# A fused gate/up stage: twelve seven-product column pairs in place of fourteen, and activations scaled in one VectorE pass

## The edit

PLAN has, behind the four front pairs, "SSN" six times in place of "SSSSN" twice and "SSSN" twice: 12 S pairs and 6 N pairs in place of 14 and 4. `xs` is made by VectorE alone, in eight steps of 128x512 that multiply by gain and `inv` at once; before, ScalarE multiplied by the gain and VectorE by `inv` in four steps of 128x1024. In the front, ScalarE takes the root ahead of splitting weight tile 1, does all of `scaled_high` and `front_silu(1)` ahead of splitting tile 3, and VectorE evacuates pair 1 ahead of the first two differences. The product "a22" goes to another half bank, and the two waits on `combined` (1 ahead of "a22", 3 ahead of "s4") become one wait for 4 ahead of "a22".

```diff
--- before.py
+++ after.py
@@ -54,7 +54,7 @@
 
 
 FRONT = 4
-PLAN = "N" * FRONT + "SSSSN" * 2 + "SSSN" * 2
+PLAN = "N" * FRONT + "SSN" * 6
 NAMES = {"S": ("a11", "s3", "s2", "s1", "a12", "a22", "s4"), "N": ("g0", "g1", "u0", "u1")}
 OPERANDS = [(p, name) for p in range(FRONT, FC) for name in NAMES[PLAN[p]]]
 OPERAND = {o: i for i, o in enumerate(OPERANDS)}
@@ -1043,12 +1043,12 @@
 
             def scaled_high(i):
 
-                act.wait_ge(n.x_ready, DC + i + 1)
+                act.wait_ge(n.x_ready, DC + 2 * i + 2)
                 act.activation(xs_hi[:, 2 * i:2 * i + 2, :], xs[:, 2 * i:2 * i + 2, :], ACT.Copy).then_inc(n.xg_hi, 1)
 
             def t_high(i):
 
-                act.wait_ge(n.x_ready, DC + DC // 2 + i + 1)
+                act.wait_ge(n.x_ready, 2 * DC + i + 1)
                 source = xs[:, CHUNKS[(0, 0, 1, 1)[i]], TOKENS[(0, 1, 1, 0)[i]]]
                 act.activation(t_hi[:, i], source, ACT.Copy).then_inc(n.xg_hi, 1)
 
@@ -1096,18 +1096,15 @@
                 act.activation(act_hi[:, d % ACT_RING, :], acts[:, d, :], ACT.Copy).then_inc(act_hi_done, 1)
 
             split_tile("ffn_up", 0, 0)
-            for k in range(DC):
-                act.activation(xs[:, k, :], x[:, k, :], ACT.Copy, scale=col("ffn_norm", k)).then_inc(n.xg_hi, 1)
+            norm_root(norm["ffn"])
             split_tile("ffn_up", 0, 1)
-            norm_root(norm["ffn"])
             front_silu(0)
             split_tile("ffn_up", 0, 2)
-            scaled_high(0)
+            for i in range(DC // 2):
+                scaled_high(i)
+            front_silu(1)
             split_tile("ffn_up", 0, 3)
-            for i in range(1, DC // 2):
-                scaled_high(i)
             split_tile("ffn_up", 0, 4)
-            front_silu(1)
             for i in range(len(T_NAMES)):
                 t_high(i)
             front_silu(2)
@@ -1682,23 +1679,21 @@
                 dve.wait_ge(gate_silu, p + 1)
                 dve.tensor_tensor(acts[:, p, :], acts[:, p, :], front_gated[:, p % 2, :], ALU.mult).then_inc(act_ready, 1)
 
-            def scaled(i):
-
-                c = xs[:, 2 * i:2 * i + 2, :]
-                dve.wait_ge(n.xg_hi, n.chunks + DC + 2 * i + 2)
-                dve.tensor_tensor(c, c, inv[:].unsqueeze(1).to_broadcast([P, 2, S]), ALU.mult).then_inc(n.x_ready, 1)
+            def scaled(k):
+
+                dve.scalar_tensor_tensor(xs[:, k, :], x[:, k, :], col("ffn_norm", k), inv[:], ALU.mult, ALU.mult).then_inc(n.x_ready, 1)
 
             def scaled_low(i):
 
                 c = slice(2 * i, 2 * i + 2)
-                dve.wait_ge(n.xg_hi, n.chunks + 2 * DC + i + 1)
+                dve.wait_ge(n.xg_hi, n.chunks + DC + i + 1)
                 dve.tensor_tensor(xs_lo[:, c, :], xs[:, c, :], plain(xs_hi[:, c, :]), ALU.subtract).then_inc(n.xg_lo, 1)
 
             b11, b12, b21, b22 = (xs[:, c, t] for c in CHUNKS for t in TOKENS)
 
             def t_low(i):
 
-                dve.wait_ge(n.xg_hi, n.chunks + 2 * DC + DC // 2 + i + 1)
+                dve.wait_ge(n.xg_hi, n.chunks + DC + DC // 2 + i + 1)
                 dve.tensor_tensor(t_lo[:, i], (b11, b12, b22, b21)[i], plain(t_hi[:, i]), ALU.subtract).then_inc(n.xg_lo, 1)
 
             def low(p, name):
@@ -1756,29 +1751,28 @@
 
             def combine_up(p):
 
-                combine(p, "a22", acts[:, p, TOKENS[0]], pair_banks(p)[0][:, TOKENS[0]], u3_sum)
+                combine(p, "a22", acts[:, p, TOKENS[0]], pair_banks(p)[1][:, TOKENS[1]], u3_sum)
 
             def combine_gate(p):
 
                 combine(p, "s4", gated[:, p % 2, TOKENS[1]], pair_banks(p)[2][:, TOKENS[1]], v_sum)
 
-            T_READY = DC + DC // 2
             front_evacuate(0)
-            for i in range(DC // 2):
-                scaled(i)
+            for c in range(DC):
+                scaled(c)
             front_gate(0)
             for i in range(DC // 2):
                 scaled_low(i)
+            front_evacuate(1)
             dve.wait_ge(n.xg_lo, n.chunks + DC + DC // 2)
-            dve.wait_ge(n.x_ready, T_READY)
+            dve.wait_ge(n.x_ready, 2 * DC)
             dve.tensor_tensor(b11, b12, b11, ALU.subtract).then_inc(n.x_ready, 1)
             dve.tensor_tensor(b12, b22, b12, ALU.subtract).then_inc(n.x_ready, 1)
-            front_evacuate(1)
-            dve.wait_ge(n.x_ready, T_READY + 2)
+            front_gate(1)
+            dve.wait_ge(n.x_ready, 2 * DC + 2)
             dve.tensor_tensor(b22, b22, b11, ALU.subtract).then_inc(n.x_ready, 1)
             t_low(0)
-            front_gate(1)
-            dve.wait_ge(n.x_ready, T_READY + 3)
+            dve.wait_ge(n.x_ready, 2 * DC + 3)
             dve.tensor_tensor(b21, b21, b22, ALU.subtract).then_inc(n.x_ready, 1)
             for i in range(1, len(T_NAMES)):
                 t_low(i)
@@ -2336,9 +2330,8 @@
                 half_product(banks[0][:, second], p, "s2", *t_split("t2"), True, True)
                 half_product(banks[2][:, first], p, "s1", *t_split("t1"), True, True)
                 half_product(banks[3][:, first], p, "a12", *scaled_part(1, 0), True, True)
-                pe.wait_ge(combined, COMBINED * i + 1)
-                half_product(banks[0][:, first], p, "a22", *t_split("t4"), True, True)
-                pe.wait_ge(combined, COMBINED * i + 3)
+                pe.wait_ge(combined, COMBINED * i + 4)
+                half_product(banks[1][:, second], p, "a22", *t_split("t4"), True, True)
                 half_product(banks[2][:, second], p, "s4", *scaled_part(1, 1), True, True)
 
             def eight_products(p):
```

## What the kernel has to compute

```python
xn = rms_norm(x, ffn_norm_g[l])                       # x * rsqrt(mean(x*x) + eps) * g
gate, up = jnp.split(xn @ w_gate_up[l], 2, axis=-1)   # 1024 x (2 * 2816)
x = x + (jax.nn.silu(gate) * up) @ w_down[l]
```

## The kernel as it stood

| | before |
|---|---|
| time, median of 3 runs | 1323.34 us (1323.09 to 1323.75) |
| time of the profiled execution | 1323.34 us |
| its span in the profile | 1321.6 us |
| PE busy | 1301.8 us (98%) |
| DVE busy | 820.4 us (62%) |
| ACT busy | 583.9 us (44%) |
| POOL busy | 460.4 us (35%) |
| chain that ended last | PE 90%, DVE 5%, ACT 2% |

### One profiled run, no edit

How to read it: one execution, slowest core, us unless ns; L and a number is a source line. 1 busy time by engine, 2 the same in 40 slices (tenths; PEclk the granted TensorE clock), 3 DMA queues, 4 the chain that set the end, 5 groups by cost and what they waited for, 6 DMA issues and landing times.

```text
span 1321.6 us, 17655 instructions
## 1 busy us (share of the span) xinstructions
PE 1301.8 (98%) x6670; PEld 1091.3 (83%) x6670; DVE 820.4 (62%) x1269; ACT 583.9 (44%) x1012; POOL 460.4 (35%) x210
## 2 busy tenths in 40 slices
PE   8999999999999999999999999999998999999998
PEld 6888888888778888888888888897778999998886
DVE  7998728233382366565524655577889888774443
ACT  5223323223243565666733345676644443433223
POOL 2455444444444444334444341343330000014441
PEclk9999999999999999999999999999999999999999
DMA  4333323223722422225232364433322323223321
GB/s 162 94 95 120 111 85 103 91 91 133 246 80 80 143 80 65 81 80 192 99 111 95 96 193 127 113 113 128 96 64 96 115 89 118 96 96 96 112 90 70
DMA packets 43260, 143.55 MB, mean 109 GB/s; under 512 B 6032, under 2 KB 6032, under 8 KB 42416
## 3 DMA queue, kind: packets, MB, share of 16 engines
q1 hardware_dynamic: 39376, 129.88, 31.3%
q10 hardware_dynamic: 3808, 12.64, 2.6%
HBM read 121.46 MB, written 10.49 MB: 100 GB/s over the span
## 4 chain that ended last, share of the span: by engine, by line
PE 90%; DVE 5%; ACT 2%; issue 1%; DMA 1%; POOL 0%; SPq 0%; DVEq 0%; ACTq 0%
PE bank L1881 29%; PE bank L1883 28%; PE bank L1882 28%; PE bank L2051 2%; PE bank L2040 1%; PE bank L2041 1%; DVE xs L1689 1%; PE bank L1905 1%; DMA x<-x_in 1%; DVE xs L1695 0%; DVE pool_sqsum L1188 0%; ACT w_hi L686 0%; PE bank L2196 0%; PE bank L2197 0%; DVE zv L1589 0%
## 5 line engine op out<-in xcount | busy, mean ns | idle before, releaser
L618 POOL TENSOR_TENSOR w_lo<-raw,w_hi 128x1024 fp32r<-128x1024 f32 (+1 forms) x148 | 366.1, 2477 | 556.5 <-ACT w_hi L686 556.4
L686 ACT ACTIVATE w_hi<-raw 128x1024 fp32r<-128x1024 f32 x149 | 156.3, 1054 | 233.5 <-PE bank L1883 186.0
L663 POOL TENSOR_TENSOR w_lo<-raw,w_hi 128x1024 fp32r<-128x1024 f32 x22 | 53.5, 2438 | 262.9 <-ACT w_hi L1090 262.9
L1881 PE MATMUL bank<-y_hi,w_hi 128*128 128x512 f32 x256 | 101.5, 396 | 0.0
L1882 PE MATMUL bank<-y_lo,w_hi 128*128 128x512 f32 x256 | 101.3, 396 | 0.0
L1883 PE MATMUL bank<-y_hi,w_lo 128*128 128x512 f32 x256 | 101.2, 395 | 0.0
L1881 PE MATMUL bank<-pool_xg,w_hi 128*128 128x512 f32 x248 | 98.4, 397 | 0.0
L1882 PE MATMUL bank<-pool_xg,w_hi 128*128 128x512 f32 x248 | 98.1, 396 | 0.0
L1883 PE MATMUL bank<-pool_xg,w_lo 128*128 128x512 f32 x248 | 98.1, 395 | 0.0
L1847 DVE TENSOR_TENSOR act<-acts,act 128x512 fp32r<-128x512 f32 x22 | 55.1, 2511 | 58.3 <-ACT act L1096 58.3
L1203 DVE TENSOR_TENSOR x<-bank,x 128x512 f32<-128x512 f32 x16 | 11.1, 692 | 118.4 <-PE bank L1883 115.0
(11 more groups left out here) (419 smaller groups left out, 3665.8 us busy)
## 6 DMA issues: line engine op xcount, KB each, us to landing
raw<-stream SPq DMA_DIRECT2D x187, 512.0 KB, 3.5
raw_x<-stream SPq DMA_DIRECT2D x18, 512.0 KB, 4.2
spill<-x ACTq DMA_DIRECT2D x2, 2048.0 KB, 7.5
xg_spill<-mla_xg ACTq DMA_DIRECT2D x2, 2048.0 KB, 11.9
rope_q<-turned_hl SPq DMA_DIRECT2D x64, 64.0 KB, 2.1
zx<-xg_spill SPq DMA_DIRECT2D x2, 1536.0 KB, 9.4
stacked<-fq SPq DMA_DIRECT2D x24, 128.0 KB
stacked<-fk SPq DMA_DIRECT2D x24, 128.0 KB
```

Of the source, the lines that this page charges most:

```text
L618: pool.tensor_tensor(w_lo[:, j % RING, 0:width], raw[:, j % RAW, 0:width], plain(w_hi[:, j % RING, 0:width]), ALU.subtract).then_inc(tile_ ...
L663: pool.tensor_tensor(w_lo[:, s, 0:D], raw[:, d % RAW, 0:D], plain(w_hi[:, s, 0:D]), ALU.subtract).then_inc(tile_lo, 1)
L686: act.activation(w_hi[:, t % RING, 0:width], raw[:, t % RAW, 0:width], ACT.Copy).then_inc(tile_hi, 1)
L1881: pe.matmul(target, a_hi, b_hi, start=start, stop=False)
```

## Measured

Slower: a run takes 0.56% more time than it did.

The kernel after takes 1331.09 us (median of 5 runs, 1330.19 to 1333.20), beside 1323.75 us (5 runs, 1323.09 to 1325.09) for the kernel before. The ratio is 1.0056, with a 95% interval of 1.0042 to 1.0069: slower by 7.3 us. The profiled execution took 1330.17 us, its span is 1328.5 us, 6.9 us more than before.

The account below looks back on a forecast made before the run. TensorE was taken to set the pace where the change acts, except at two stops. Pairs +2.5, second stop +2.9, short waits saved -1.2 gave +4.2 us: 1327.5 us, range 1322.0 to 1330.5.

Parts of the forecast that it names:

- the second stop of TensorE: TensorE's 3.68 us wait in the first S pair, behind a front copy; forecast to end about 2.9 us later.
- the first stop: TensorE's 3.08 us wait in the front, behind VectorE's evacuation of pair 1; forecast not to go.
- the plan's share of the forecast loss: Stretch of pairs: two S pairs turned into N add about 2.5 us, less most of 1.3 us of waits.
- the tile is ready near 987 us: Front: tile 3, split behind pair 1's evacuation and silu, ready near 987 us, where TensorE resumed at 986.30.
- The price of tile 1: Front: tile 1's high part waits for the root and falls on VectorE's scalings, plus 2.2 us.
- The fused scaling: VectorE in the front: eight fused steps in place of four add about 0.7 us.
- short waits: TensorE's other waits in the S stretch, some 1.3 us; the looser plan can save most of that.
- The strongest other way: Front: fused scalings at full speed beside GpSimd, pair 1 evacuated in time, both stops shrink: about 1318 us; faster, chance 0.14.

Follow-up runs that it names:

- both kernels that had this gap: Splits of tiles 3 and 4 late on the kernel before, 1323.36 us; VectorE's order of before on the kernel after, late splits kept, 1328.73 us.

## Review

### Why the direction was right and the size wrong

The forecast was 1327.5 us, range 1322.0 to 1330.5; the time is 1331.09 us. The direction was right, the size of the loss was not: 4.2 us were forecast over the 1323.34 us known then, 7.3 us were measured. The direction was in part luck. The forecast had the front lose 2.9 us at the second stop of TensorE (the one in the first seven-product pair), and nothing at the first; in the kernel after, the first stop grew by 8.5 us and the second was gone. Only the plan's share of the forecast loss came as forecast.

**The main cause.** In the new order ScalarE splits weight tile 3 only behind the silu of pair 1. GpSimd then issues the tile's low part at 983.36 us, inside a run of nine VectorE operations that all read two tensors from SBUF and follow each other without a gap up to 991.95 us. GpSimd's operation took 10.8 us in place of 2.40, TensorE stood for 11.6 us, and the first pair of the seven-product scheme began 9.2 us later. Letting VectorE wait for that one operation, an idle wait of 2.25 us, made the kernel 3.4 us faster (1327.68). Putting back the splits of tiles 3 and 4 alone made it 3.7 us faster (1327.43); putting the split of tile 1 back too, so that all of ScalarE's splits stood where they were, made it 6.6 us faster (1324.49). So the order of the splits carries 6.6 of the 7.3 us. What tile 1's place alone costs while tiles 3 and 4 are split late was not measured.

**The step that failed: "the tile is ready near 987 us".** The forecast saw that evacuating pair 1 earlier would not help, because the split of tile 3 now stands behind it; that was right. It then left GpSimd's operation about 3 us, much as beside the scalings before, where two took 6.25 us, and so put the growth of the first stop at nothing in its sum. There VectorE was the one held: its four scalings took 9.07 us. In the new place it is the other way about: VectorE's operations kept their length, GpSimd's took 10.8 us, and TensorE resumed at 994.30 us in place of 986.30. The forecast took one price for a collision, and one side that pays it.

The Trainium skill, "SBUF — State Buffer", section "Who interferes with whom", says that a VectorE instruction with two SBUF inputs contends with a GpSimd instruction that reads SBUF, and that "Issue order, not op shape, decides who blocks". The first part agrees with the traces: VectorE's 0.68 us product took 2.84 us beside a GpSimd operation. In its section "Summary: rules for kernel authors" the same page of the Trainium skill has the second one to issue blocked "until the first finishes". Here GpSimd, issued 0.05 us behind the start of a 1.21 us operation, was not done until that one and seven more had passed, so the measurement decides: 10.8 us.

**The second stop, forecast to end about 2.9 us later by growth of VectorE's work, missed in the kernel after.** VectorE reached the evacuation of pair 2 at 991.86 us, where before it was 994.18: 2.3 us earlier, as it paid nothing for tiles 3 and 4. But the two raw tiles of the first seven-product pair are loaded only when the low parts of tiles 3 and 4 are done, the second of those at 996.94 us. VectorE stood 5.78 us, at the end for the transfer; its first weight sum began at 1000.48 us in place of 996.24, and ScalarE's copy at 1011.13 in place of 1005.43. The stop there is gone only because TensorE was late too.

**The price of tile 1 was about right.** The forecast had that moving its split behind the root puts its low part beside the scalings, for 2.2 us. With the other splits early, undoing this one move shortened the scalings from 11.76 to 9.69 us and the kernel from 1327.43 to 1324.49 us. The kernel at 1327.43, with only tiles 3 and 4 split early, has ScalarE's copy at 1008.25 us, 2.8 us later than before: the shift that was forecast, of a kernel in which VectorE pays for all four operations.

**The fused scaling was about right.** It was given 0.7 us; with two GpSimd operations beside it in both kernels it took 9.61 in place of 9.07 us.

**The plan was about right.** Two pairs at 1.2 us more (2.4 us, taken as 2.5 in the sum), less most of 1.3 us of short waits, were forecast at 1.3 us net; the plan alone measured 1.1 us (0.1 to 2.6). The stricter wait ahead of "a22" had no price in the forecast. TensorE stood 1.1 us there once in the kernel after, and in no kernel with an order put back or with the added wait.

**The strongest other way did not come.** It supposed that the fused scalings would run at full speed beside GpSimd. Undisturbed ones start about 0.66 us apart (ScalarE's high parts, each released by two of them, start 1.32 us apart), so eight are 5.3 us; they took 9.61.

**The slow clock.** Behind the 11.60 us of idleness TensorE ran its first 14 matmuls at a spacing of 0.43 us in place of 0.235 us. The rows of 983 to 1000 us show it, the kernel after first and then the kernel before, with us, busy time of TensorE, weight loads, VectorE, ScalarE and GpSimd, then the granted clock (0.61 and 0.90), DMA share and GB/s. At full speed the clock is 2.4 GHz; a spacing of nearly twice the usual one is its lower level of 1.2 GHz.

```profile
983.00:1000.00 17.00, 5.70 (x14) 4.47 (x15) 11.54 (x12) 6.49 (x8) 13.58 (x2) 0.61 0.21 69
983.00:1000.00 17.00, 13.92 (x57) 11.17 (x57) 16.21 (x20) 6.78 (x9) 0.00 (x0) 0.90 0.23 84
```

From 994.30 to 1000.39 us, 14 matmuls took 6.09 us, where at 0.235 us each they would take 3.3: 2.8 us lost. Before, the eight from 986.30 to 989.81 us took 3.51 us, 1.6 us more than at full speed. So the clock adds about 1.2 us to the first stop; without a second stop, some 1.5 us of slow running there (16 matmuls spaced 0.214 us in place of 0.119) are saved.

**The sum of the parts.** First stop +8.5, its slow clock +1.2, its start 0.5 us earlier -0.5, second stop -3.5, its slow clock -1.5, the new wait ahead of "a22" +1.1, plan +2.5, other short waits gone -1.3: +6.5 us, beside 6.9 us measured between the spans.

What stays open is why GpSimd gets in between two VectorE operations in some places and not in others. Three kernels have the same run of four VectorE operations (high part subtracted from `xs`) with no gap, and in each GpSimd's low part of tile 4 was issued 1.6 us into it. In the kernel before and in the one with the splits of tiles 3 and 4 put back it was done in about 3 us, and VectorE's run took 6.8 us in place of 4.6. In the one with all splits put back it took 5.30 us: it ended at 984.49 us, 2.35 us behind the start of the first VectorE operation that reads PSUM, and VectorE's run was not lengthened. GpSimd's rows, in this order:

```profile
978.03 3.01 POOL L618 TENSOR_TENSOR w_lo<-raw,w_hi 128x1024 fp32r<-128x1024 f32 x1 [3.21 <-ACT w_hi L686]
980.98 3.00 POOL L618 TENSOR_TENSOR w_lo<-raw,w_hi 128x1024 fp32r<-128x1024 f32 x1 [3.33 <-ACT w_hi L686]
979.19 5.30 POOL L618 TENSOR_TENSOR w_lo<-raw,w_hi 128x1024 fp32r<-128x1024 f32 x1 [4.66 <-ACT w_hi L686]
```

VectorE's list is the same in the last two kernels. So an unbroken run of VectorE operations can hold GpSimd off, but does not always; what decides it no run here shows.

### What to carry to other kernels

An operation on the critical path that shares its memory access with a busier engine has no fixed duration: look up what the other engine does in the very stretch where a new order puts it, and allow for either side paying. Moving a step earlier on one engine (here the evacuation of pair 1) gains nothing if what releases the next engine is a different step that moves back (here the split of tile 3); with all of ScalarE's splits put back there was no stop left in the front, but TensorE stood at the first seven-product pair in its place (3.29 and 3.16 us), and the time was 1324.49 us, no faster than the kernel before. Where a short operation of one engine stands behind a long run of another, one wait put into the run can pay: 2.25 us of idle VectorE bought 3.4 us here.

### What the runs showed of the hardware that was not expected

- One GpSimd operation of 2.40 us took 10.8 us when issued into a gapless run of nine VectorE operations that read two SBUF tensors each, and those VectorE operations took their usual 1.21 and 0.68 us. It ended 2.3 us behind the start of the first VectorE operation that read PSUM. In another kernel one took 5.30 us in the same way, and ended 2.35 us behind such a start.
- The same collision has another outcome with a gap: with 1.81 us of idle VectorE, GpSimd's slowest operation took 3.35 us, in both kernels that had this gap, and then a VectorE operation of 0.68 us took 2.85 us.
